# Expert results summed by an accumulating DMA in DRAM, and a third branch's outputs as three fp32r products on pairs of chunks

### Which function is being tuned?

```python
# first block, each of two layers (S = 256 tokens, D = 1024; each branch is 512 wide)
o_a = (mla_branch(...)  * silu(za)) @ w_o_mla[l]     # [256, 512] @ [512, 1024]
o_b = (swa_branch(...)  * silu(zb)) @ w_o_swa[l]
o_c = (diff_branch(...) * silu(zc)) @ w_o_diff[l]
g = sigmoid(gcols).reshape(B, S, 3, D)
y = (g[:, :, 0] * o_a + g[:, :, 1] * o_b + g[:, :, 2] * o_c) @ w_out[l]
x = x + gate * rms_norm(y, g_post[l])
...
# end of the second block: mixture of experts (8 experts, hidden width 3584, top 2)
gates = sum(top_w[..., None] * one_hot(top_idx, 8), axis=1)
out = zeros_like(t)
for e in range(8):
    h_e = silu(t @ w1[e]) * (t @ w3[e])              # [256, 1024] @ [1024, 3584], twice
    out = out + gates[:, e:e + 1] * (h_e @ w2[e])    # [256, 3584] @ [3584, 1024]
h = h + out
return rms_norm(h, norm_final)
```

### What does the change do?

In the loop over expert items, the eight matmuls, the lower part of the result and the four additions go; ScalarE writes the scaled result as float32 rows to a tile of its own, and GpSimd issues an indirect DMA that adds these rows to a copy of the running sum in DRAM (rows of empty places go to spare rows behind the tokens). The list of row numbers comes from two matmuls that already listed the rows to gather, now with two columns. The sum is stored in DRAM at the start and loaded back during the last item, whose own result is still added by matmuls. In the attention, branch c is split and multiplied as a and b are, and a PSUM bank holds two chunks for all three branches, and VectorE handles 512 elements in one instruction.

```diff
-    token_no = np.arange(S).reshape(S // P, P).T
+    token_no = np.stack([np.arange(S).reshape(S // P, P).T, np.ones((P, S // P))], axis=2).reshape(P, -1)
+    spare_row = S + np.arange(P)[:, None] * np.array([[1.0, -1.0]]) - np.array([[0, 2 * S]])
...
     def o_parts(br):
 
-        return (oa_hi, oa_lo) if br == "a" else (h_upper, h_lo[:, 0:4])
+        return (h_upper, h_lo[:, 0:4]) if br == "b" else (oa_hi, oa_lo)
...
         def branch_out(br, l, c):
-            if br != "c":
-                tile, j = ("wo" + br, l, c // 4), c // 2 % 2
-                n, col = first[tile] + j, slice(P * (c % 2), P * (c % 2) + P)
-                if c % 2 == 0:
-                    pe.wait_ge(lower_ready, when(lower_ready, n))
-                b = claim("gemm", ("wo" + br, l, c), y_ready, br, l, c)
-                hi, lo = upper_tile(n), upper_source(n)[1]
-                for k in range(4):
-                    m = product(b[:, 0:S], (hi[:, k, col], lo[:, k, col]), [o_[:, k] for o_ in o_parts(br)], k == 0, k == 3)
-                m.then_inc(psum_ready, wrote("wo" + br, l, c))
-                return
-            if c % 4 == 0:
-                wo_slot[br] = take("wo" + br, l, c // 4)
-            w = wo_slot[br]
-            chunk(("wo" + br, l, c), "gemm", y_ready, (br, l, c), 4,
-                  lambda k: w[:, k, P * (c % 4):P * (c % 4) + P], lambda k: o[br][:, k])
+            tile, j = ("wo" + br, l, c // 4), c // 2 % 2
+            n, col = first[tile] + j, slice(P * (c % 2), P * (c % 2) + P)
+            if c == 0:
+                pe.wait_ge(o_split, when(o_split, br, l))
+            if c % 2 == 0:
+                pe.wait_ge(lower_ready, when(lower_ready, n))
+            hi, lo = upper_tile(n), upper_source(n)[1]
+            for k in range(4):
+                m = product(wo_bank[br][:, S * (c % 2):S * (c % 2) + S], (hi[:, k, col], lo[:, k, col]),
+                            [o_[:, k] for o_ in o_parts(br)], k == 0, k == 3)
+            if c % 2:
+                m.then_inc(psum_ready, wrote("wo" + br, l, c // 2))
+                upper_used[n] = ticks.counts["psum_ready"]
             if c % 4 == 3:
-                release("wo" + br, l, c // 4)
+                release(*tile)
...
-        def scatter():
-
-            for r, n in enumerate(SC):
-                t, half = divmod(r, 2)
-                for part in (y_hi, y_lo):
-                    m = nc.tensor.matmul(bank[n], slots[:, P * t:P * t + P], part[:, 512 * half:512 * half + 512],
-                                         start=part is y_hi, stop=part is y_lo)
-                yield r, m
+        def list_rows():
+
+            for t in range(NT):
+                m = nc.tensor.matmul(bank[FREE][:, 0:2], pick_tok[:, t], token_no[:, t], start=(t == 0), stop=(t == NT - 1))
+            return m
...
@@ -1442,33 +1433,26 @@
             if not first:
                 pe.wait_ge(item_vector, at(item_vector, i, "xe", items=-1))
             up(1, 0, 0, 1)
+            if first:
+                list_rows().then_inc(psum_ready, wrote("own rows"))
...
             up(1, 1, 0, 1)
-            if first:
-
-                owed[0] = sum(tick(item_products, "scatter", r) for r in range(4))
-            else:
-                pe.wait_ge(item_vector, at(item_vector, i, "hid", 0))
-                pe.wait_ge(item_vector, at(item_vector, i, "y"))
-                for r, m in scatter():
-                    m.then_inc(item_products, tick(item_products, "scatter", r))
             up(1, 1, 2, 3)
-            if not first:
-                pe.wait_ge(item_vector, at(item_vector, i, "add", 2))
...
             if first:
+                pe.wait_ge(route_ready, when(route_ready, "own rows"))
                 pe.wait_ge(route_ready, when(route_ready, "gates"))
-            else:
-                pe.wait_ge(item_vector, at(item_vector, i, "add", 3))
...
+            if not first:
+                pe.wait_ge(item_scalar, at(item_scalar, i, "y", 1))
             down(0)
...
-            for t in range(NT):
-                m = nc.tensor.matmul(bank[FREE][:, 0:1], pick_tok[:, t], token_no[:, t:t + 1],
-                                     start=(t == 0), stop=(t == NT - 1))
-            m.then_inc(item_products, tick(item_products, "rows"))
+            list_rows().then_inc(item_products, tick(item_products, "rows"))
...
         def upper_rows(br, l):
-            act.wait_ge(o_ready, when(o_ready, "b", l, 7))
+            act.wait_ge(o_ready, when(o_ready, "c", l, 3) if br == "c" else when(o_ready, "b", l, 7))
+            if br == "c":
+                act.wait_ge(psum_ready, when(psum_ready, "woa", l, 3))
             nc.scalar.activation(o_parts(br)[0], o[br], ACT.Copy).then_inc(o_upper_ready, tick(o_upper_ready, br, l))
...
+            form_upper(first["woc", l, 0])
             token_root("sub", l, n=8)
-            for n in range(PIECES):
-                form_upper(first["out", l, 0] + n)
-            for c in range(KD):
-                act.wait_ge(y_ready, when(y_ready, "sum", l, c))
-                nc.scalar.activation(h_hi(c), gates[:, c], ACT.Copy).then_inc(h_upper_ready, tick(h_upper_ready, "y", l, c))
+            form_upper(first["woc", l, 0] + 1)
+            upper_rows("c", l)
+            for n in range(2, PIECES):
+                form_upper(first["woc", l, 0] + n)
+            for c in range(0, KD, 2):
+                act.wait_ge(y_ready, when(y_ready, "sum", l, c // 2))
+                nc.scalar.activation(h_hi(c, 2), gates[:, c:c + 2], ACT.Copy)\
+                    .then_inc(h_upper_ready, two(h_upper_ready, "y", l, c))
+                form_upper(first["out", l, 0] + c // 2)
...
-                                                   (item_products, at(item_products, i, "half", NH - 1, items=-1))], "y")
+                                                   (item_products, at(item_products, i, "half", NH - 1, items=-1))], "y",
+                                     to=y_rows)
                     elif step == "hid":
                         if first and n == 1:
...
 
-        def split_y(l, c):
-            dve.wait_ge(h_upper_ready, when(h_upper_ready, "y", l, c))
-            V.tensor_tensor(h_lo[:, c], gates[:, c], h_hi(c).bitcast(F32), ALU.subtract)\
-                .then_inc(h_split, tick(h_split, "y", l, c))
+        def split_y(l, n):
+            c, pair = 2 * n, slice(2 * n, 2 * n + 2)
+            dve.wait_ge(h_upper_ready, when(h_upper_ready, "y", l, c + 1))
...
-            def branch_in(br, c):
-                b = psum(dve, "wo" + br, l, c)
-                dst = gates[:, c] if br == "a" else tmp[:, c % 2]
-                V.scalar_tensor_tensor(dst, gates[:, KD * "abc".index(br) + c], 1.0, b[:, 0:S], ALU.add, ALU.mult)\
-                    .then_inc(y_ready, tick(y_ready, br, l, c))
+            def branch_in(br, n):
+                b = psum(dve, "wo" + br, l, n)
+                pair = slice(2 * n, 2 * n + 2)
+                at_ = KD * "abc".index(br) + 2 * n
+                part = (tmp, probsT[:, 0])[n % 2]
+                V.scalar_tensor_tensor(gates[:, pair] if br == "a" else part, gates[:, at_:at_ + 2], 1.0,
+                                       b.rearrange("p (a s) -> p a s", a=2), ALU.add, ALU.mult)\
+                    .then_inc(y_ready, tick(y_ready, br, l, n))
                 if br != "a":
-                    dve.wait_ge(y_ready, when(y_ready, br, l, c))
-                    m = V.tensor_tensor(gates[:, c], gates[:, c], tmp[:, c % 2], ALU.add)
+                    dve.wait_ge(y_ready, when(y_ready, br, l, n))
+                    m = V.tensor_tensor(gates[:, pair], gates[:, pair], part, ALU.add)
                     if br == "c":
-                        m.then_inc(y_ready, tick(y_ready, "sum", l, c))
+                        m.then_inc(y_ready, tick(y_ready, "sum", l, n))
 
             def sub_norm(c):
                 r = spread_root("sub", l, first=4 * (c // 2))[:, S * (c % 2):S * (c % 2) + S]
...
-            for c in range(KD):
-                branch_in("a", c)
-                if c == 0:
+            for n in range(4):
+                branch_in("a", n)
+                if n == 0:
                     lower_rows("b", l)
-                if c > 1 and c % 2 == 0:
-                    lower((("wob", l, (c // 2 - 1) // 2), (c // 2 - 1) % 2))
+                if n > 0:
+                    lower((("wob", l, (n - 1) // 2), (n - 1) % 2))
             lower((("wob", l, 1), 1))
-            for c in range(KD):
-                branch_in("b", c)
-                if c == 1:
+            for n in range(4):
+                branch_in("b", n)
+                if n == 0:
                     inverse_tokens("sub", l, n=8)
-                if c in (3, 4):
-                    sub_norm(2 * c - 6)
-                    sub_norm(2 * c - 5)
-                if c > 4 and c % 2:
-                    lower((("out", l, 0), c // 2 - 2))
-            for c in range(KD):
-                branch_in("c", c)
-                if c > 0:
```

(152 more changed lines are left out.)

### What did one profiled run look like?

How to read it: one execution, slowest core, us unless ns; L and a number is a source line. 1 busy time by engine, 2 the same in 40 slices (tenths; PEclk the granted TensorE clock), 3 DMA queues, 4 the chain that set the end, 5 groups by cost and what they waited for, 6 DMA issues and landing times.

```text
span 2131.0 us, 33431 instructions
## 1 busy us (share of the span) xinstructions
PE 2088.6 (98%) x12878; PEld 1876.8 (88%) x12878; DVE 1638.0 (77%) x1957; ACT 1289.3 (61%) x1568; POOL 52.6 (2%) x38
## 2 busy tenths in 40 slices
PE   5999999999999999999999999999999999999998
PEld 5899999999999989999998888888888888888886
DVE  6657985658885765556636899898989989898987
ACT  2645553655644654344635777777777777777776
POOL 0000000000000300000000000000000000000000
PEclk7999999999999999999999999999999999999999
DMA  9975455656335524554638999999999999999991
GB/s 292 244 237 171 157 152 137 144 179 197 113 125 168 165 80 158 178 180 136 204 120 316 375 369 362 375 361 380 358 376 358 364 370 368 373 366 370 368 364 60
DMA packets 313637, 541.77 MB, mean 254 GB/s; under 512 B 68028, under 2 KB 208240, under 8 KB 313528
## 3 DMA queue, kind: packets, MB, share of 16 engines
q1 hardware_dynamic: 306384, 530.81, 72.4%
q10 hardware_dynamic: 5704, 4.19, 0.7%
q0 software_dynamic: 1440, 5.24, 0.6%
HBM read 538.09 MB, written 2.12 MB: 253 GB/s over the span
## 4 chain that ended last, share of the span: by engine, by line
PE 92%; DVE 4%; ACT 2%; DMA 2%; issue 1%; ACTq 0%; SPq 0%; DVEq 0%
PE bank L722 26%; PE bank L724 26%; PE bank L723 26%; PE bank L669 2%; PE bank L875 1%; PE bank L1305 1%; PE bank L682 1%; PE bank L1420 1%; PE bank L707 1%; DMA ring<-in_w_in 1%; PE bank L858 1%; PE bank L848 1%; PE bank L1369 1%; DVE piece_lo L2577 1%; DMA ring<-in_w_ada 1%
## 5 line engine op out<-in xcount | busy, mean ns | idle before, releaser
L2840 DVE TENSOR_TENSOR w_lo<-pool,w_hi 128x2048 fp32r<-128x2048 f32 x336 | 766.3, 2291 | 92.9 <-ACT w_hi L2063 91.1
L2063 ACT ACTIVATE w_hi<-pool 128x2048 fp32r<-128x2048 f32 x336 | 641.6, 1918 | 155.9 <-PE bank L724 155.9
L722 PE MATMUL bank<-w_hi,xe_hi 128*128 128x512 f32 x896 | 354.5, 396 | 0.0
L724 PE MATMUL bank<-w_hi,xe_lo 128*128 128x512 f32 x896 | 349.6, 390 | 0.0
L723 PE MATMUL bank<-w_lo,xe_hi 128*128 128x512 f32 x896 | 349.1, 390 | 0.0
L722 PE MATMUL bank<-h_upper,upper 128*128 128x256 f32 x1056 | 312.3, 296 | 3.8 <-DVE h_lo L2377 3.2
L723 PE MATMUL bank<-h_lo,upper 128*128 128x256 f32 x1056 | 299.8, 284 | 0.0
L724 PE MATMUL bank<-h_upper,ring_lo 128*128 128x256 f32 x1056 | 299.7, 284 | 0.0
L2278 DVE TENSOR_TENSOR ring_lo<-ring,upper 128x1024 fp32r<-128x1024 f32 x148 | 180.0, 1222 | 103.3 <-ACT upper L1582 102.9
L2577 DVE TENSOR_TENSOR piece_lo<-ring,piece_hi 128x1024 fp32r<-128x1024 f32 x118 | 145.0, 1237 | 96.5 <-ACT piece_hi L1571 96.2
L722 PEld LDWEIGHTS bank<-h_upper,upper 128*128 128x128 f32 x1056 | 203.2, 192 | 6.6 <-issue 4.8
(11 more groups left out here) (419 smaller groups left out, 3434.1 us busy)
## 6 DMA issues: line engine op xcount, KB each, us to landing
pool<-in_od_exp_w SPq DMA_DIRECT2D x336, 1024.0 KB, 7.4
ring<-in_w_in SPq DMA_DIRECT2D x48, 1024.0 KB, 5.4
ring<-in_ev_ffn_w SPq DMA_DIRECT2D x33, 1024.0 KB, 5.4
ring<-in_w_ada SPq DMA_DIRECT2D x24, 1024.0 KB, 6.8
ring<-in_od_w_in SPq DMA_DIRECT2D x12, 1024.0 KB, 6.0
ring<-in_ev_w_in SPq DMA_DIRECT2D x10, 1024.0 KB, 5.4
ring<-in_w_in SPq DMA_DIRECT2D x32, 256.0 KB, 4.5
ring<-in_w_out SPq DMA_DIRECT2D x8, 1024.0 KB, 5.1
```

The source lines that it names most:

```text
L722: nc.tensor.matmul(b, left[0], right[0], start=first, stop=False, skip_group_check=True)
L724: return nc.tensor.matmul(b, left[1], right[0], start=False, stop=last, skip_group_check=True)
L2063: nc.scalar.activation(w_hi[q % 3], ring_slot(q), ACT.Copy)\
L2840: V.tensor_tensor(w_lo[q % 3], ring_slot(q), w_hi[q % 3].bitcast(F32), ALU.subtract)\
```

### How fast was the old version?

| | |
|---|---|
| time, median of 3 runs | 2136.7 us (2134.66 to 2137.38) |
| profiled execution, its own time | 2132.88 us |
| its span in the trace | 2131.0 us |
| TensorE matmul busy | 2088.6 us, 98% |
| VectorE busy | 1638.0 us, 77% |
| ScalarE busy | 1289.3 us, 61% |
| mean DMA rate | 254 GB/s |
| chain that ended last | TensorE 92%, VectorE 4%, ScalarE 2%, DMA 2% |

### What was expected?

The prediction took TensorE to bound the experts, with VectorE already busy for 14.18 of 15 us at the attention's third branch. Its sum was 2136.7 - 12.7 + 6 = 2130 us, range 2122 to 2137.

### What happened to the run time?

Run time stayed within half a per cent, up by 0.35%.

The changed kernel takes 2141.9 us (median of 20 runs, 2134.60 to 2147.36) against 2133.3 us for the kernel before in the same comparison (20 runs, 2128.65 to 2138.50). The ratio is 1.0035, with a 95% interval of 1.0025 to 1.0046: it is slower by about a third of a per cent. The profiled execution took 2141.55 us, with a span of 2139.5 us.

A forecast was written before the change was run, and what follows sets the result against it.

The forecast's parts named there:

- The experts: Expert loop: TensorE is the bound, so dropping eight matmuls per item gives back about 12.7 us over seven items.
- The DMA: Expert items: about 0.5 MB more traffic per item should be absorbed by some 40 us of weight stock.
- The way to the slower side: Experts: accumulating DMA saturates queues, items keep 121.29 us, attention loses 6 us or more: 2143 us; chance of slower 0.12.
- The attention term: Attention layers: TensorE's standstills outweigh the 2.1 us saved on branch c's products; about 3 us lost per layer, 6 in all.
- The other terms: Whole kernel: a starting time of 2136.7 us, and 12.7 us taken off in the expert items.
- The two waits: Attention: TensorE stands still some 3 us before branch c and 2 to 3 us before the output projection.

The follow-up runs named there:

- The expert part alone: Attention put back as in the kernel before, accumulating DMA in the expert loop kept; against the kernel before: 2121.5 us, ratio 0.9943.
- the attention part alone: Experts put back with eight matmuls per item, branch c split and pairs in all branches kept; against the kernel before: 2154.6 us, ratio 1.0092.

### Why was the prediction wrong?

Predicted were 2130 us (2122 to 2137), with a chance of 0.12 for a slower kernel; measured were 2141.9 us, against 2133.3 for the kernel before. The change makes the kernel slower because, in each attention layer, TensorE has to wait for VectorE at the third branch, and because its clock falls to half behind these waits. With that branch alone put back to plain fp32 matmuls, without its splits, the kernel takes 2121.1 us instead of 2141.9 us. With the waits left in place and TensorE kept busy through them by products of constants (filler) it takes 2130.6 us: of the 20.8 us, 11.3 are given back when the clock is held up, and the other 9.4 are the waiting, less what the faster products save.

**The experts were right, by mechanism and size.** The prediction took eight matmuls at 0.23 us off each of seven loop items, 12.7 us in all, because TensorE is busy all through an item. The expert part alone measured 2121.5 against 2134.0 us, 12.5 us less, and the length of an item went from 121.4 to 119.5 us.

**The DMA was read rightly.** The DMA share of 0.99 looked like a limit, and the prediction held that it wasn't, from weights that landed 7.2 us after issue in a ring with some 40 us of stock. After the change the share is 1.01 at 378 GB/s instead of 367, the weights land in 7.6 us, and the item is shorter nonetheless. The way to the slower side that the prediction named, a saturated DMA with items that keep their 121.29 us, did not happen; that its time of 2143 us is near the measured one is chance. The Trainium skill, page "Perfetto Trace Analysis", section "Roofline", says that a core that runs alone is bounded by its 16 DMA engines at about 435 GB/s and not by its 358 GB/s share of the memory; the 378 GB/s here agree with it, and no run here reaches that bound.

**The attention term was the step that failed.** "About 3 us lost per layer, net, or 6 us in all" measured 20.7 us with the attention part alone. The other terms were close: the sum started from 2136.7 us, the median of three runs, where 20 runs give 2133.3, and 2133.3 - 12.5 + 20.7 is 2141.5 us. It went wrong twice:

- The two waits were found, but their net cost was sized too small. Some 3 us before the third branch and 2 to 3 us before the output projection were expected, against the 2.1 us that the products save; that is 2.9 to 3.9 us, of which the sum took the low end. The waits measured 3.93 us and 0.31 + 2.44 us. In the second layer, from branch b's last product to the third chunk of the output projection, the kernel before took 14.65 us (627.23 to 641.88). With the change and the clock held up by filler it took 19.71 us (631.43 to 651.14). That is 5.1 us net per layer and not 3. The first wait came longer because all that VectorE still has to do when branch b ends stands one behind the other: the end of normalising the rows, a weight piece of 1.22 us, the last pair in 0.68 and 0.69 us, and 1.22 us for splitting the rows.
- The clock was not in the sum at all. In the changed kernel the same stretch takes 21.06 us (634.05 to 655.11), 1.35 us more than with filler. Behind it the window from 654 to 660 us has a granted clock of 0.72: part of it at 1.2 GHz instead of 2.4. A run of products that starts at 641.88 in the kernel before and reaches its fifteenth at 643.56, 1.68 us, takes 3.15 us with the change (655.11 to 658.26), another 1.5 us. That makes some 3 us in the second layer. The first layer, with the same waits, loses as much: 21.08 us for the stretch (315.98 to 337.06) against 19.60 with filler, and 1.6 us behind it, until the products start 0.12 us apart again. Together that is about 6 us. The Trainium skill, page "TensorE: Matmul & The Clock Gate", section "HAM oscillation — how this bites in real kernels", counts the cost of a lowered clock as half of the time spent at it. By that rule a clock of 0.72 over 6 us costs 0.28 x 6 = 1.7 us, an estimate; the 1.5 us from the matched starts agree. The matched starts, before:

```profile
641.88 0.28 PE L722 MATMUL bank<-h_upper,upper 128*128 128x256 f32 x1
...
643.56 0.28 PE L724 MATMUL bank<-h_upper,ring_lo 128*128 128x256 f32 x1
```

and with the change:

```profile
655.11 0.58 PE L729 MATMUL bank<-h_upper,upper 128*128 128x256 f32 x1 [2.44 <-DVE ring_lo L2270]
...
658.26 0.35 PE L731 MATMUL bank<-h_upper,ring_lo 128*128 128x256 f32 x1
```

**What stays open** is how the rest of the 11.3 us that the filler gave back, about 5 us, comes about. It lies in stages behind the attention that the change doesn't touch. From the third chunk of the second layer's output projection to the first expert product the one trace of each kernel shows 508.9 us before (641.88 to 1150.73), 509.3 with filler (651.14 to 1160.43), and 516.5 with the change (655.11 to 1171.62), of which 1.5 are the half clock just named. In part these later falls of the clock come and go from one execution to the next: the kernel with the expert part alone, whose attention is as before, began its first item 4.4 us late in its trace, and took 512.0 us here (642.63 to 1154.67). But over all executions they go with the unfilled waits. The mean granted clock of an execution was 0.981 to 0.985 in the 24 runs of the two kernels that have them (the change, and its attention part alone), and 0.985 to 0.991 in the 36 runs of the four others that were timed beside them. The average is 0.983 with the change and 0.988 with filler; over some 2140 us that is about 10 us, an estimate, or nearly all that the filler gave back. Why the clock falls again in stages up to hundreds of us behind a wait was not shown.

### What carries over to other kernels?

A cheaper form of a product is only worth its TensorE time where the engine that prepares its operands has room in that stretch: 2.1 us of matmul time per layer were bought here with five more splits of 1.22 us on an engine that was already busy for 14.18 of 15 us. Price a new standstill of TensorE at its length plus what is lost at half clock behind it. Where the wait can't be moved, try filling it: products of constants were worth 11.3 us here, though not making the waits at all was worth 20.8. Work that stands in the stream of an engine that never idles, such as the eight matmuls per item here, came back in full when it went: 12.5 us measured, 12.7 expected.

### What did the runs show of the hardware?

- Behind a standstill of 2.44 us TensorE's clock was found at half, products starting 0.21 instead of 0.12 us apart, and useless products in the same wait kept it at 1.00. In the second layer the slow starts came at once; in the first, three products behind the same standstill still started 0.12 us apart (337.28 to 337.52), and the slow ones came after them.
- An indirect DMA that adds 128 rows of 4 KB into DRAM landed in 10.4 us and took GpSimd 1.6 us to issue, while the core's DMA engines moved 378 GB/s in all, without delaying the items.
- A DMA share of 0.99 was no limit for these items: with the change the same 16 engines moved 378 instead of 367 GB/s, at a share of 1.01, and an item took 1.8 us less.
